# First stage and HGRN without a barrier between them

### Which function is being tuned?

```python
def rmsnorm(x, g):
    x32 = x.astype(jnp.float32)
    y = x32 * lax.rsqrt(jnp.mean(x32 * x32, axis=-1, keepdims=True) + EPS)
    return (y * g.astype(jnp.float32)).astype(x.dtype)

def adaln(cond, w_mod, b_mod):
    m = (jax.nn.silu(cond) @ w_mod + b_mod)[:, None, :]
    return jnp.split(m, 3, axis=-1)
...
sh_s, sc_s, gt_s = adaln(c, w_mod[l], b_mod[l])
h_s = rmsnorm(xs, norm_gain[l]) * (1 + sc_s) + sh_s
parts = jnp.split(h @ w_in, np.cumsum(EVEN_SPLITS)[:-1].tolist(), axis=-1)
q_a, z_f, z_b, v_a, g_a, q_b, k_b, v_b, g_b = parts
o_a, s_fin = hgrn2_bidirectional(q_a, z_f, z_b, v_a, lb, s0)
```

### What does the change do?

Tokens are loaded in the order 16 to 19 (context), then 14, 15, 12, 13 and so on down to 0 and 1. The first stage handles the four context tiles only, and no barrier follows it. For the sixteen latent tiles, sum of squares (`XS`), root (`XR`, as Ln and Exp), scaling (`XN`), transposes (`XT`) and the writes to `hT_all` (`XA`, `XV`) are pieces in the list of HGRN, at places given by `X_PLACE`; the places of all other pieces are unchanged. The first stage's buffers now lie in places that HGRN does not yet use. GpSimd's memsets and both first weight loads are issued inside the first stage. HGRN's matmuls wait for the tiles that they read.

```diff
-    OPEN = {plan.index(("out", 0)), plan.index(("rg",))}
+    OPEN = {plan.index(("pre",)), plan.index(("out", 0)), plan.index(("rg",))}
...
+    X_PLACE = {
+        "XS": {14: 3340, 15: 3341, 12: 3655, 13: 3656, 10: 4094, 11: 4095, 8: 4096, 9: 4097, 6: 4742, 7: 4743, 4: 5750, 5: 5751, 2: 5754, 3: 5755, 0: 6208, 1: 6209},
+        "XR": {3: 3660, 2: 4100, 1: 5753, 0: 6210},
+        "XN": {14: 3000, 15: 3001, 12: 3002, 13: 3003, 10: 3600, 11: 3601, 8: 3602, 9: 3603, 6: 5540, 7: 5541, 4: 5542, 5: 5543, 2: 6406, 3: 6407, 0: 6408, 1: 6409},
+        "XT": {(3, 0): 3700, (3, 1): 3710, (2, 0): 4150, (2, 1): 4160, (1, 0): 5524, (1, 1): 5790, (0, 0): 6200, (0, 1): 6600},
+        "XA": {(3, 0): 3955, (3, 1): 3956, (2, 0): 4110, (2, 1): 4120, (1, 0): 6206, (1, 1): 6207, (0, 0): 6460, (0, 1): 6461},
+        "XV": {(3, 0): 3100, (3, 1): 3110, (2, 0): 3610, (2, 1): 3620, (1, 0): 5710, (1, 1): 5711, (0, 0): 6412, (0, 1): 6413},
+    }
...
-    PRE_STEPS = [("W", 0, 0), ("X", 0), ("W", 0, 1), ("X", 1), ("W", 0, 2), ("X", 2), ("W", 0, 3)]
-    PRE_STEPS += [("X", n) for n in range(3, 10)]
...
+    PRE_W = [(0, cb) for cb in range(4)]
+    X_ORDER = [16, 17, 18, 19, 14, 15, 12, 13, 10, 11, 8, 9, 6, 7, 4, 5, 2, 3, 0, 1]
+    X_LOADS = [8, 9, 7, 6, 5, 4, 3, 2, 1, 0]
+    X_BUFFER = {8: 0, 9: 1, 7: 2, 6: 3, 5: 0, 4: 1, 3: 4, 2: 5, 1: 0, 0: 1}
+    X_SEM = ["xin0", "xin1", "xraw0", "xraw1", "xraw2", "xraw3"]
...
@@ TensorE @@
-            for x in PRE_STEPS:
-                if x[0] == "W":
-                    W(*x[1:])
-                elif x[1] >= 1:
-                    turn_tile(p, 2 * x[1] - 2, L)
-                    turn_tile(p, 2 * x[1] - 1, L)
-            turn_tile(p, 18, L)
-            turn_tile(p, 19, L)
+            W(0, 0)
+            W(0, 1)
+            W(0, 2)
+            for i in range(16, 20):
+                q.wait_ge(*sg["xn"].at((p, i)))
+                for k in range(8):
+                    ins = pe.transpose(out=out_turned(k)[:, 128 * (i % 4):128 * (i % 4 + 1)], in_=x_xn(L, i)[:, 128 * k:128 * (k + 1)], identity=ident_b)
+                ins.then_inc(*sg["xnT"].up((p, i)))
+            W(0, 3)
...
+            def have(*at):
+                q.wait_ge(*sg["hT_act"].at((0, *at)))
+                q.wait_ge(*sg["hT_dve"].at((0, *at)))
+
+            def XT(at):
+                g, a = at
+                have(*{(3, 0): (4,), (3, 1): (4,), (2, 0): (3, 0), (2, 1): (3, 1), (1, 0): (2, 0), (1, 1): (1, 0), (0, 0): (1, 1), (0, 1): (0, 0)}[at])
+                for i in range(4 * g, 4 * g + 4):
+                    q.wait_ge(*sg["xn"].at((0, i)))
+                for k in range(4 * a, 4 * a + 4):
+                    for i in range(4 * g, 4 * g + 4):
+                        ins = pe.transpose(out=x_turned(g, k)[:, 128 * (i % 4):128 * (i % 4 + 1)], in_=x_xn(lays[0], i)[:, 128 * k:128 * (k + 1)], identity=ident_b)
+                ins.then_inc(*sg["xnT"].up((0, "half", g, a)))
...
             def V(i):
+                have(i // 4)
...
             def Z(u, d, b):
+                have(4 if u[0] == 1 else 2 * u[2] + b)
...
@@ ScalarE @@
+        def x_square(i):
+            L, jp = lays[0], i // 2
+            q.wait_ge(*sg[X_SEM[X_BUFFER[jp]]].at((0, jp)))
+            if i != X_ORDER[0]:
+                q.wait_ge(*sg["ssq"].at((0, X_ORDER[X_ORDER.index(i) - 1])))
+            act.activation(out=L.junk, in_=x_tile(L, i), func=AF.Square, accum_out=L.stats[:, i:i + 1]).then_inc(*sg["ssq"].up((0, i)))
+
+        def x_root(g):
+            four = lays[0].stats[:, 4 * g:4 * g + 4]
+            for i in range(4 * g, 4 * g + 4):
+                q.wait_ge(*sg["ssq"].at((0, i)))
+            act.activation(out=four, in_=four, func=AF.Ln, scale=1.0 / 1024, bias=EPS).then_inc(*sg["rms"].up((0, g)))
+            q.wait_ge(*sg["rms"].at((0, g)))
+            act.activation(out=four, in_=four, func=AF.Exp, scale=-0.5).then_inc(*sg["rstd"].up((0, g)))
...
+            W(0, 0)
+            x_square(16)
+            x_square(17)
+            W(0, 1)
+            x_square(18)
+            x_square(19)
+            x_root(4)
+            W(0, 2)
+            W(0, 3)
...
+            def XA(at):
+                g, a = at
+                q.wait_ge(*sg["xnT"].at((0, "half", g, a)))
+                for k in (4 * a, 4 * a + 1):
+                    ins = act.activation(out=hT_all[:, k, 512 * g:512 * (g + 1)], in_=x_turned(g, k), func=AF.Identity, scale=Amod[:, 0, 0, k:k + 1], bias=fm[:, 0, k, 0:1])
+                ins.then_inc(*sg["hT_act"].up((0, g, a)))
...
@@ VectorE @@
+        def x_scale(i):
+            L, n = lays[0], X_ORDER.index(i)
+            q.wait_ge(*sg["rstd"].at((0, i // 4)))
+            if n >= 8:
+                was = X_ORDER[n - 8]
+                q.wait_ge(*sg["xnT"].at((0, was) if was >= 16 else (0, "half", was // 4, 1)))
+            ts(x_xn(L, i).rearrange("p (a n) -> p a n", a=2), x_tile(L, i), L.stats[:, i:i + 1], ALU.mult).then_inc(*sg["xn"].up((0, i)))
...
+            cast(0, 0)
+            cast(0, 1)
+            take(0, 0)
+            for i in range(16, 20):
+                x_scale(i)
+            cast(0, 2)
+            take(0, 1)
+            cast(0, 3)
+            take(0, 2)
+            take(0, 3)
...
+            def XV(at):
+                g, a = at
+                q.wait_ge(*sg["xnT"].at((0, "half", g, a)))
+                for k in (4 * a + 2, 4 * a + 3):
+                    ins = ts(hT_all[:, k, 512 * g:512 * (g + 1)], x_turned(g, k), Amod[:, 0, 0, k:k + 1], ALU.mult, s2=fm[:, 0, k, 0:1], op1=ALU.add)
+                ins.then_inc(*sg["hT_dve"].up((0, g, a)))
...
@@ GpSimd @@
-            q.wait_ge(*sg["fm"].at((0, 15)))
+            H = lays[p + 1]
+            for d in range(2):
+                pool.memset(H.c[d], 0.0).then_inc(*sg["hg_zero0"].up(d))
+            for a in range(2):
+                pool.memset(H.step[a], 1.0).then_inc(*sg["hg_ones"].up(a))
+                q.wait_ge(*sg["hg_ones"].at(a))
+                ins = pool.memset(H.step[a].rearrange("p (n i) -> p n i", i=33)[:, :, 32 if a == 0 else 0], 0.0)
+            ins.then_inc(*sg["hg_step"].up(0))
+            q.wait_ge(*sg["wm_act"].at((0, 1)))
+            load_w(1)
+            q.wait_ge(*sg["wm_act"].at((0, 3)))
             load_w(0)
-            load_w(1)
+            nextw[0] = 2
...
@@ SyncE @@
+            weights(0)
+            load(8)
+            weights(1)
+            load(9)
+            state_in(0, lays[p + 1])
+            weights(2)
+            weights(3)
+            q.wait_ge(*sg["wm_dve"].at((0, 2)))
+            load(7)
+            q.wait_ge(*sg["wm_act"].at((0, 2)))
+            load(6)
+            q.wait_ge(*sg["xn"].at((p, 17)))
+            load(5)
+            q.wait_ge(*sg["xn"].at((p, 19)))
+            load(4)
+            q.wait_ge(*sg["mod_mm"].at((0, 11)))
+            load(3)
+            q.wait_ge(*sg["mod_mm"].at((0, 15)))
+            load(2)
+            q.wait_ge(*sg["xn"].at((p, 11)))
+            load(1)
+            q.wait_ge(*sg["xn"].at((p, 9)))
+            load(0)
...
```

More of the change, by code:

```diff
@@ L194, in lay @@
         if kind == "pre":
[L195 to L201, removed]
+            H = lay(("hgrn",))
+            hT_k = hT_f32.rearrange("p (k x) -> p k x", k=8)
+            yT_f32 = yT_all.rearrange("p k t -> p (k t)").bitcast(F32)
+            L.raw = [hT_k[:, 4 * half:4 * half + 4, 512 * c:512 * (c + 1)] for c in range(2) for half in range(2)]
+            L.wm = [r[:, 2048:4096].bitcast(BF16).rearrange("p (k n) -> p k n", k=8) for r in (H.qd_f32, H.kq_f32)]
+            L.silub, L.stats = H.silub, H.stats
+            pair = lambda v: v.rearrange("p (j a n) -> p j a n", j=2, a=2)
+            first_half = [L.raw[half].rearrange("p (j a) n -> p j a n", a=2) for half in range(2)]
+            L.xbuf = [pair(yT_f32[:, 1280:3328]), pair(H.Mb_f32)] + first_half + [pair(H.qd_f32[:, 2048:4096]), pair(H.kq_f32[:, 2048:4096])]
+            L.junk = yT_f32[:, 3328:3840].bitcast(BF16).rearrange("p (a n) -> p a n", a=2)
+            places = [(H.gs_f32, 0), (H.gs_f32, 512)] + [(H.late, 512 * n) for n in range(4)] + [(H.Mf_f32, 0), (H.Mf_f32, 512)]
+            L.xn = [v[:, c0:c0 + 512].bitcast(BF16) for v, c0 in places]
         if kind == "hgrn":
@@ L207, in lay @@
             L.step = [LA.f32(528) for _ in range(2)]
-            L.qd = [[LA.bf16(1024) for _ in range(2)] for _ in range(4)]
-            L.kq = [[LA.bf16(1024) for _ in range(2)] for _ in range(4)]
+            L.qd_f32, L.kq_f32 = LA.f32(4096), LA.f32(4096)
+            L.qd, L.kq = ([[v[:, 512 * (2 * s_ + d):512 * (2 * s_ + d + 1)].bitcast(BF16) for d in range(2)] for s_ in range(4)] for v in (L.qd_f32, L.kq_f32))
             L.kd = [LA.bf16(512).rearrange("p (i d) -> p i d", d=128) for _ in range(2)]
-            L.Mb = [LA.bf16(32 * 128).rearrange("p (n v) -> p n v", v=128), LA.bf16(8 * 128).rearrange("p (n v) -> p n v", v=128)]
-            L.Mf = LA.bf16(16 * 128).rearrange("p (n v) -> p n v", v=128)
```

(71 more changed lines are left out.)

### Where does the old version spend its time?

How to read it: one execution, slowest core, us unless ns; L and a number is a source line. 1 busy time by engine, 2 the same in 40 slices (tenths; PEclk the granted TensorE clock), 3 DMA queues, 4 the chain that set the end, 5 groups by cost and what they waited for, 6 DMA issues and landing times.

```text
span 1352.0 us, 20374 instructions; the slowest of 8 cores (1332.9 to 1352.0 us)
## 1 busy us (share of the span) xinstructions
PE 937.4 (69%) x6481; PEld 447.9 (33%) x6481; DVE 916.2 (68%) x1449; ACT 870.0 (64%) x1302; POOL 126.6 (9%) x128
## 2 busy tenths in 40 slices
PE   1359967776775678886888769976765556750984
PEld 1234433343333334443444324432222222210331
DVE  2445768788788524454464556765999888998775
ACT  4577878697896715553756444457878888793322
POOL 0100101001010141011100110002022221010000
PEclk9998988798896889998999979998877778875898
DMA  9950123003011174658320567742122120007276
GB/s 297 239 102 5 15 26 31 14 1 44 2 19 22 15 135 45 83 90 95 59 33 1 157 138 236 229 153 21 15 20 20 19 20 1 5 0 264 94 209 227
DMA packets 111673, 108.17 MB, mean 80 GB/s; under 512 B 68880, under 2 KB 91600, under 8 KB 110800
## 3 DMA queue, kind: packets, MB, share of 16 engines
q0 software_dynamic: 79120, 29.37, 18.9%
q1 hardware_dynamic: 32448, 77.49, 17.6%
HBM read 108.39 MB, written 24.15 MB: 98 GB/s over the span
## 4 chain that ended last, share of the span: by engine, by line
DVE 28%; PE 27%; issue 17%; ACT 14%; DMA 10%; DVEq 1%; POOLq 1%; POOL 1%; SPq 0%; ACTq 0%
DVE phase L1267 11%; DVE phase L1259 8%; PE psum L769 7%; PE psum L865 5%; PE psum L589 5%; DVE phase L1270 4%; DMA y_all<-phase 3%; PE psum L638 3%; DMA phase<-w_mod 3%; ACT phase L1055 1%; DVE persist L1259 1%; ACT phase L1225 1%; ACT phase L1136 1%; ACT persist L954 1%; DMA phase<-xall 1%
## 5 line engine op out<-in xcount | busy, mean ns | idle before, releaser
L589 PE MATMUL psum<-persist 128*128 128x512 bf16 x1280 | 327.3, 409 | 121.1 <-ACT phase L1210 93.7
L1259 DVE TENSOR_TENSOR phase<-psum,phase 128x512 f32<-128x512 f32 (+4 forms) x228 | 154.3, 694 | 151.7 <-ACT phase L1138 60.7
L589 PEld LDWEIGHTS psum<-persist 128*128 128x128 bf16 x1280 | 129.3, 104 | 298.3 <-issue 181.5
L769 PE MATMUL psum<-persist 128*128 128x512 bf16 x640 | 157.9, 397 | 29.6 <-POOLq L1853 8.2
L865 PE MATMUL psum<-phase,persist 128*128 128x512 bf16 x640 | 154.2, 396 | 27.0 <-DVE phase L1259 27.0
L944 ACT ACTIVATE phase<-phase 128x1024 bf16<-128x1024 f32 x60 | 63.2, 1054 | 138.2 <-DVE phase L1259 129.7
L1267 DVE SCALAR_TENSOR_TENSOR phase<-phase,psum 128x128 f32<-128x128 f32 x304 | 105.2, 346 | 37.7 <-PE psum L674 6.5
L1267 DVE SCALAR_TENSOR_TENSOR phase<-psum,persist,phase 128x256 bf16<-128x256 f32 (+4 forms) x131 | 107.2, 862 | 12.3 <-ACT phase L1021 4.0
L1259 DVE TENSOR_TENSOR phase<-phase 128x2560 f32<-128x2560 f32 (+7 forms) x61 | 90.2, 1487 | 29.5 <-ACT phase L1225 26.2
L1267 DVE SCALAR_TENSOR_TENSOR phase<-phase 128x512 bf16<-128x512 f32 (+3 forms) x84 | 96.7, 1182 | 16.5 <-ACT phase L1202 12.1
L1123 ACT ACTIVATE phase<-phase 128x768 bf16<-128x768 f32 (+1 forms) x64 | 50.1, 789 | 88.7 <-DVE phase L1259 88.6
(11 more groups left out here) (140 smaller groups left out, 1404.5 us busy)
## 6 DMA issues: line engine op xcount, KB each, us to landing
phase<-xall SPq DMA_DIRECT2D x20, 1024.0 KB, 13.9
xres<-phase SPq DMA_DIRECT2D x10, 1024.0 KB, 8.5
phase<-xres SPq DMA_DIRECT2D x10, 1024.0 KB, 6.7
y_all<-phase SPq DMA_DIRECT2D x10, 1024.0 KB, 8.6
phase<-w_mod SPq DMA_DIRECT2D x8, 1024.0 KB, 16.9
persist<-w_in_e POOLq DMA_DIRECT2D x32, 256.0 KB, 9.0
persist<-w_mod POOLq DMA_DIRECT2D x16, 512.0 KB, 7.1
phase<-pm SPq DMA_DIRECT2D x4, 1280.0 KB, 7.7
```

The lines of the kernel that those rows point to most:

```text
L589: ins = pe.matmul(out, lhsT=w[:, k, c0:c0 + n], rhs=rhs_of(k), start=k == 0, stop=k == 7)
L769: ins = pe.matmul(bk, lhsT=w[:, k, c0:c0 + 128], rhs=hT_all[:, k, t0:t0 + 512], start=k == 0, stop=k == 7)
L1259: return dve.tensor_tensor(out=out, in0=in0, in1=in1, op=op)
```

### How long did it take before?

| what, in the slowest core | us |
|---|---|
| span | 1352.0 |
| busy in the span: TensorE / VectorE / ScalarE | 937.4 / 916.2 / 870.0 |
| last scaled tiles of the first stage end | 88.4 |
| first projection of HGRN in the chain | 88.6 |
| last `V` ends, load of the next weights is issued | 163.0 |
| these weights have landed | 176.8 |
| HBM traffic in 0 to 20, 20 to 40, 40 to 60 us | 266, 321, 202 GB/s |
| same in 60 to 70, 70 to 80, 80 to 90, 90 to 100 us | 307, 223, 37, 6 GB/s |
| eight transposes of one tile | 1.01 |
| one tile scaled by its norm, VectorE | 0.75 |

### What did the forecast say?

ScalarE was taken as the tighter engine, with TensorE and loads as other bounds: 38 us sooner, less 35 of latent work, plus 16 hidden, less 7 for late loads, gains about 12 us: 1343 us, 8 in 10 between 1331 and 1355.

### Faster or slower?

The kernel now needs 3.0% more time.

The changed kernel took 1397.09 us (median of 4 runs, 1394.79 to 1400.57). Its time against the kernel before is 1.0301, 95% interval 1.0259 to 1.0343: slower by about 3%. Its profiled execution took 1398.19 us, with a span of 1396.7 us. Some single runs of several kernels were slower, most by 40 us or more, with one die at a lower clock; medians and ratios here leave them out.

The account below looks back on a forecast made before the run.

Parts of the forecast that it names:

- HGRN starts about 38 us sooner: At the start of HGRN: context tiles come first, written by about 50.3 us instead of waiting until 88.4 us.
- ScalarE sets the price: 35 us of work less 16 of its idle time, plus 7 for stops: In HGRN's list for head 0: moved latent work costs ScalarE 35 us, 16 hidden in idle time; late loads cost 7.
- The 26 us: In HGRN's list for head 0: the predicted net lengthening, 35 us of ScalarE work less 16 hidden, plus 7.
- my step: In HGRN's list: ScalarE is the tighter engine, so VectorE's share, about 20 us on a half idle engine, costs nothing.
- All latent tiles land near 80 us, a third bound: In HGRN's list: all 16 latent tiles still land near 80 us; their norm, transposes and projections follow.
- the 7 us that I had taken off for stops by late loads: In HGRN's in-order lists: each late load also stops the work behind it, taking 7 us off the gain.
- Later heads keep it: In the heads after head 0: the gain of about 12 us stays, since their order is unchanged.
- The strongest way to the other side, 1364 us: In HGRN's list: squares waiting for loads delay ScalarE's gate pieces; 38 us won, 35 work and 12 waits paid.
- "slower": Whole kernel: the outcome that the change makes it slower, given chance 0.11.

### Why was the prediction wrong?

The forecast was 1343 us (1331 to 1355), faster; the kernel took 1397 us, 3% more than before.

**The main cause.** The latent tiles' norm and transposes, placed as pieces in HGRN's list, run one after another across the engines instead of side by side. From the first gate projection to the last value projection the list took 131.9 us (68.95 to 200.8) instead of 74.4 (88.6 to 163.0): 57.5 us more. With the same pieces ordered as a pipeline ahead of the list, and nothing else changed, the list took 73.4 us and the kernel 1360.2 us, a ratio of 1.0055 instead of 1.0301. That run moved the work out of the list. No run tried other places inside it, so it is shown that these places cost this much, not that every place in the list would. The second cause is that the list could start only at 69.0 us, since head 0's weights, issued by 28.7 us, landed at 68.8. Together: 57.5 - 19.6 = 37.9 us, which is the delay of the last value projection.

**"HGRN starts about 38 us sooner": missed by half.** The context tiles were written at 51.0 us, near the 50.3 that was read from the rows of before. But I looked only at the tiles and forgot the other operand. Before the change the first weights were issued from 47.7 us on, and the barrier let no projection start before 88 us, so that no row showed a wait for them; but parts of them took up to 33.3 us to land there too. Now head 0's share the DMA engines with the loads of `w_mod` and tokens. Here are the queues of the changed kernel from 30 to 68 us (packets, MB, share of the engines' time):

```profile
q1 hardware_dynamic: 3431, 8.77, 75.9%
q0 software_dynamic: 4361, 1.28, 34.0%
```

The weights' queue gets even more packets through than the other, but 0.29 KB each against 2.6 KB. So the weights' 1.28 MB took as long as 8.77 MB of the others. The Trainium skill, "DMA: Bandwidth & Descriptors", section "Queues, rings and completion order", says that each DMA engine takes turns between its queues at the boundaries of packets. The trace agrees in kind, with 4361 packets beside 3431. With the last 12 tiles' loads held back until the weights had landed, the first projection came at 56.3 us instead of 69.0 and the kernel took 1383.3 us, a ratio of 1.0222: late weights are about a quarter of the loss.

**"ScalarE sets the price: 35 us of work less 16 of its idle time, plus 7 for stops": the step that failed.** The 26 us were in truth 57.5. The sizes were about right: between 68.8 and 201.2 us the moved work kept ScalarE busy 18.3 us with squares and 11.6 with writes, TensorE 13.7 with transposes, VectorE 11.0 with scaling and 8.0 with writes. What was wrong is to take the largest of these shares and subtract idle time. The places in the list give each group only one way through, square, root, scale, transpose, write, and behind it stands the next gate projection in TensorE's order; VectorE's writes run beside ScalarE's, the rest mostly follow one another. Of 18.3 + 13.7 + 11.0 + 11.6 = 54.6 us of such work the chain of waits holds 39.5 us (squares 12.0, transposes 11.9, scaling 8.1, writes 7.5) and 2.4 us of roots. The remaining 15 or so of the 57.5 us are mainly time for which the profile names no wait ("issue"): 17 us of the chain instead of 2, a part of it inside the squares and the rest at the hand-overs. More of ScalarE's gate work on the chain, 8 us, and fewer gate and value projections, 7 us, nearly cancel. The idle time that I meant to fill was ScalarE's waiting for TensorE's projections (16.6 us between 88 and 165 us before the change), which are in turn held up by the moved work. Cutting the scaling short took 8 us from VectorE, and the list was through 6.9 us sooner, where my step said 0; cutting the squares short took 12.5 us from ScalarE, and the list was through 8.1 us sooner.

**"All latent tiles land near 80 us, a third bound": not the bound.** The last two loads were issued only at 103.0 and 104.3 us, as they wait for buffers that scaled tiles give back, and even so ScalarE waited for tiles 2.3 us in all up to 130 us, none of it after 50 us. So the 7 us that I had taken off for stops by late loads were not there. Only in the kernel with the pieces as a pipeline ahead of the list did the loads set the pace (15.5 us of its chain).

**"Later heads keep it": held, with the sign turned.** Head 1's weights are issued 39 us later than before, and attention starts 40 us later.

**"The strongest way to the other side, 1364 us": right kind, wrong size.** I priced waits at 12 us on top of ScalarE's 35 and gave "slower" 0.11. I hadn't checked whether a group's steps could overlap at all at the places given.

A smaller part is the clock: in the three windows of 20 us from 100 to 160 us TensorE was granted on average 0.68, 0.83 and 0.76 of 2.4 GHz, where the kernel before had 0.83, 1.00 and 1.00 with TensorE nearly always busy. The same gate and value projections took 73.1 us of TensorE's time instead of 70.0, so some 3 us of the 57.5 may be the clock's.

### What carries over to other kernels?

When work is moved into the idle time of in-order lists, add up first those of its steps that will lie on the chain of waits, and the hand-overs between them: here 42 and some 15 us, where the busiest engine's own share was 30. In the run with a pipeline, where the engines worked on several groups at once, the same work did not cost this sum. Whatever is to start earlier, list all its operands and ask when each lands under the traffic of the earlier time; a load whose wait never showed may have been hidden by the very barrier that is taken away. Work that nothing but its own loads limits, as here the norm of tokens, may already be cheapest as a pipeline beside those loads: as such it cost 42 us ahead of the list (51.7 to 93.6 us), and made the list 57.5 us longer inside it.

### What did the runs show of the hardware?

- A load with small packets beside bulk loads got little bandwidth: from 30 to 68 us it moved 4361 packets beside 3431, but 1.28 MB beside 8.77 MB. Four parts of 256 KB took up to 40.15 us to land under this traffic, 28.45 us with the last 12 tiles' loads held back, and 12.63 us when alone (head 1's weights in the changed kernel).
- The granted clock fell to half in the wait for the weights: in the window from 50 to 55 us of the changed kernel TensorE did nothing and the clock was 0.50, and the first 16 matmuls after it took 4.97 us, those from 90.87 us on, with the clock at 1.00 from 90 to 95 us, 3.61 us.
